# Three of twelve projections with tokens on partitions and split weights, in a convolutional decoder layer on eight cores

### Which function is being tuned?

```python
def mixer_layer(h, buf_a, buf_b, norm_g, w_in, ...):
    z = rmsnorm(h, norm_g)
    proj = jnp.einsum('btd,de->bte', z, w_in)            # D = 1024, nine blocks of 1024 columns
    a_val, a_glu, a_gate, b_h, b_c, b_b, b_gate, m_a, m_b = jnp.split(proj, SPLIT_IDX, axis=-1)
    u_a = a_val * jax.nn.sigmoid(a_glu)
    c_a, new_buf_a = causal_dwconv(buf_a, u_a, conv_a_w)     # 31 taps
    c_a = layernorm(c_a + conv_a_b, ln_a_g, ln_a_b)
    y_a = jax.nn.silu(c_a) * jax.nn.silu(a_gate)
    u_b = b_c * b_h
    c_b, new_buf_b = causal_dwconv(buf_b, u_b, conv_b_w)     # 3 taps
    y_b = b_b * c_b * jax.nn.silu(b_gate)
    merged = (jax.nn.sigmoid(m_a) * jnp.einsum('btc,cd->btd', y_a, w_pa)
              + jax.nn.sigmoid(m_b) * jnp.einsum('btc,cd->btd', y_b, w_pb))
    h = h + jnp.einsum('btd,de->bte', merged, w_out)
    return h, new_buf_a, new_buf_b
# then y = rmsnorm(h, final_norm_g), in float32
```

### What was edited?

Three projections, the a-branch merge gate (`ma`), the a-branch projection (`pa`) and the output projection (`out`), swap their operands: the tokens (128x128) are stationary and 512 weight columns move, in float32r, into a full bank. Each float32 operand is replaced by a high part (ScalarE copies it to float32r) and a low part (the rest, by GpSimd for the weights and VectorE for the tokens), and three products high x high, low x high, high x low are added up. The weights are split in quarters of a chunk (128x1024), with six buffers for either part. The sample token no longer goes through TensorE in these chunks: VectorE multiplies each of the eight 128x512 weight blocks of a chunk by the token's value and adds them up in PSUM, then transposes in blocks of 32, reduces and lets TensorE add the quarters. The `pa` result is turned back to channels on partitions by eight transposes on TensorE before the merge. The final norm now has its sum along the row, by ScalarE's accumulation. The order of the chunks after `mb` is new, with `agate` and `ma`, `pa` and `pb` alternating; the ring has four slots, the tiles four banks, and a slot of a split chunk comes free only when GpSimd has its last low part and VectorE its last sample product. 1 MB more is loaded (x and the final gain, row by row).

```diff
...
+SPLIT = ("ma", "pa", "out")
...
-          ("agate", 0), ("agate", 1), ("ma", 0), ("ma", 1), ("pa", 0), ("pa", 1), ("out", 0), ("out", 1)]
...
-
-TILES = [(kind, PER * half + q) for kind, half in CHUNKS for q in range(PER)]
+          ("bgate", 0), ("bb", 0), ("bgate", 1), ("bb", 1), ("mb", 0), ("mb", 1), ("agate", 0), ("ma", 0),
+          ("agate", 1), ("ma", 1), ("pa", 0), ("pb", 0), ("pa", 1), ("pb", 1), ("out", 0), ("out", 1)]
+SPLITS = [chunk for chunk in CHUNKS if chunk[0] in SPLIT]
...
-BANKS = 5
-SLOTS = 6
+BANKS = 4
+SLOTS = 4
+KQ = K // 4
+PARTS = 6
...
+        w_high, w_low = sb_split("w_high", PARTS, KQ, CW), sb_split("w_low", PARTS, KQ, CW)
...
+        def dot_acc(r):
+
+            return {3: conv_sum[:, CW:2 * CW], 5: conv_sum[:, 0:CW]}.get(r, dot_bank[:, :])
...
                     sp.dma_start(past_s[:, :], past).then_inc(past_in, 16)
                 if c >= SLOTS:
 
-                    sp.wait_ge(tile_done, PER * (c - SLOTS + 1))
-                sp.dma_start(ring[:, c % SLOTS, :, :, :], w_rest[c - 2]).then_inc(w_loaded[c % SLOTS], 16)
+
+                    if CHUNKS[c - SLOTS] in SPLITS:
+                        r = SPLITS.index(CHUNKS[c - SLOTS])
+                        sp.wait_ge(w_low_ready, 4 * r + 4)
+                        sp.wait_ge(dot_step[r % 2], K * (r // 2 + 1))
+                    else:
+                        sp.wait_ge(tile_done, LAST_TILE[c - SLOTS] + 1)
+                sp.dma_start(ring[:, c % SLOTS, :], w_rest[c - 2]).then_inc(w_loaded[c % SLOTS], 16)
+                if CHUNKS[c] == ("pb", 0):
...
+                    sp.dma_start(x_rows, tail_in[0]).then_inc(tail_loaded, 16)
+                    sp.dma_start(gain_rows, tail_in[1]).then_inc(tail_loaded, 16)
...
+            def low_part(n):
+                pool.wait_ge(w_high_ready, n + 1)
+                G.tensor_tensor(w_low[:, n % PARTS, :, :], raw(n), w_high[:, n % PARTS, :, :].bitcast(F32), ALU.subtract)\
+                    .then_inc(w_low_ready, 1)
...
-            for j in range(K):
-                wait_emptied(pool, AT["out", j])
-                G.tensor_tensor(hg[:, j, :], h[:, j, :], const(j, C_FINAL).broadcast_to([P, TS]), ALU.mult)\
-                    .then_inc(hg_ready, 1)
...
+                low_part(n)
+
+            pool.wait_ge(tail_loaded, 32)
...
+            def high_part(n):
+                c = CHUNKS.index(SPLITS[n // 4])
+                if n % 4 == 0:
+                    wait_loaded(act, c)
+                if n >= PARTS:
+
+                    r, q = (n - PARTS) // 4, (n - PARTS) % 4
+                    act.wait_ge(tile_done if q == 3 else part_done, AT[SPLITS[r]] + 1 if q == 3 else 3 * r + q + 1)
+                A.activation(w_high[:, n % PARTS, :, :], raw(n), ACT.Copy).then_inc(w_high_ready, 1)
...
+            HIGH_AFTER = {("mb", 5): (0, 1), ("mb", 6): (2,), ("mb", 7): (3,), ("agate", 3): (4, 5), ("agate", 4): (6, 7),
+                          ("agate", 5): (8, 9), ("pa", 0): (12, 13), ("pb", 0): (14, 15), ("pa", 1): (16, 17), ("pb", 4): (18,),
+                          ("pb", 5): (19,), ("pb", 6): (20,)}
...
+            A.activation(sq0, h[:, columns(0)], ACT.Square, accum_out=h_squares[:, 0:1]).then_inc(h_squared, 1)
...
+            A.activation(root_h[:, :], h_squares[:, 1:2], ACT.Sqrt, scale=1.0 / D, bias=eps_h[:, 0:1]).then_inc(h_root, 1)
...
+            def merge(pair):
+                js, half = slice(2 * pair, 2 * pair + 2), pair // 2
+                dve.wait_ge(rows_turned, half + 1)
+                wait_emptied(dve, AT["pb", 2 * pair + 1])
+                V.tensor_tensor(merged[:, js, :], conv_sum[:, OWN * js.start:OWN * js.stop].rearrange("p (k t) -> p k t", k=2),
+                                mix_b[:, js, 0:OWN], ALU.add).then_inc(merged_ready, 1)
...
+            def sample_product(r, k):
+                kind, _ = SPLITS[r]
+                acc, step = dot_acc(r), dot_step[r % 2]
+                w = raw(4 * r + k // KQ)[:, k % KQ, :]
+                one_token = {"ma": z[:, k, TZ - 1:TZ], "pa": ya[:, k, OWN:TS], "out": merged_s[:, k:k + 1]}[kind]
+                if kind == "out":
+                    dve.wait_ge(merged_s_ready, k // 2 + 1)
+                if kind == "pa" and k % PER == 0:
+                    dve.wait_ge(ya_ready, k // PER + 1)
+                if k == 0:
+                    wait_loaded(dve, CHUNKS.index(SPLITS[r]))
+                    if r:
+                        dve.wait_ge(dot_turn, {1: 1, 2: 2, 3: 2, 4: 4, 5: 4}[r])
+                    V.tensor_scalar(out=acc, in0=w, scalar1=one_token, scalar2=None, op0=ALU.mult).then_inc(step, 1)
+                else:
+                    dve.wait_ge(step, K * (r // 2) + k)
+                    V.scalar_tensor_tensor(out=acc, in0=w, scalar=one_token, in1=acc, op0=ALU.mult, op1=ALU.add).then_inc(step, 1)
+
+            def turn_products(r):
+                dve.wait_ge(dot_step[r % 2], K * (r // 2 + 1))
+                if r:
+                    dve.wait_ge(dot_ready, r)
+                V.transpose(dot_turned[:, :], dot_acc(r)).then_inc(dot_turn, 1)
...
+            def add_products(r):
+                dve.wait_ge(dot_turn, r + 1)
+                if r > 1:
+                    dve.wait_ge(sample_summed, r - 1)
+                V.tensor_reduce(dot_part[:, r % 2, :], dot_turned[:, :].rearrange("p (b i) -> p b i", i=SQ), AX.X, ALU.add)\
+                    .then_inc(dot_ready, 1)
...
+                if (kind, j) == ("ma", 1):
+                    for k in range(6):
+                        sample_product(2, k)
+                        sample_product(3, k)
+                if (kind, j) == ("pa", 0):
+                    for k in (6, 7):
+                        sample_product(2, k)
+                        sample_product(3, k)
+                    turn_products(2)
+                if (kind, j) == ("pb", 0):
...
+            def split_chunk(t):
+                kind, half = TILES[t]
+                r = SPLITS.index((kind, half))
+                wait_emptied(pe, t - BANKS)
+                high, low, low_ready, per_low = {"ma": (st_z, st_z_low, z_low, PER), "pa": (st_ya, st_ya_low, ya_low, PER),
+                                                 "out": (st_z, st_z_low, m_low, 2)}[kind]
+                for k in range(K):
+                    n = 4 * r + k // KQ
+                    if half == 0 and k % per_low == 0:
+                        pe.wait_ge(low_ready, k // per_low + 1)
+                    if k % KQ == 0:
+                        pe.wait_ge(w_low_ready, n + 1)
+                    for i, (rows, w) in enumerate(((high, w_high), (low, w_high), (high, w_low))):
+                        last = T.matmul(psum(t), rows[:, k, :], w[:, n % PARTS, k % KQ, :],
+                                        start=(k == 0 and i == 0), stop=(k == K - 1 and i == 2))
+                    if k % KQ == KQ - 1 and k < K - 1:
+                        last.then_inc(part_done, 1)
+                last.then_inc(tile_done, 1)
...
+            def sum_sample(r):
+                pe.wait_ge(dot_ready, r + 1)
+                T.matmul(sample_sum[:, SQS * r:SQS * (r + 1)], quarters[:, :], dot_part[:, r % 2, :], start=True, stop=True)\
+                    .then_inc(sample_summed, 1)
...
+            def turn(half):
+
+                wait_emptied(pe, AT["pa", half])
+                pe.wait_ge(c_added, 1)
+                if half:
+                    pe.wait_ge(dot_turn, 4)
+                for j in range(PER * half, PER * (half + 1)):
+                    last = T.transpose(conv_sum[:, P * j:P * (j + 1)], mix_a[:, P * j:P * (j + 1)], ident[:, :])
+                last.then_inc(rows_turned, 1)
...
+                if (kind, j) == ("pa", 0):
+                    pe.wait_ge(mix_s_ready, QUARTERS)
+                    sum_sample(1)
+                if (kind, j) == ("pb", 2):
+                    pe.wait_ge(mix_s_ready, 2 * QUARTERS)
+                    sum_sample(2)
...
```

More of the change, by code:

```diff
@@ L10 @@
 F32 = mybir.dt.float32
+F32R = mybir.dt.float32r
 CORES = 8
@@ L130, in psum, with plain, raw, columns @@
         def psum(t):
-            return bank[t % BANKS][:, 0:width(t)]
+            return bank[t % BANKS][:, 0:CW if TILES[t][0] in SPLIT else width(t)]
+        def plain(slot):
+            return ring[:, slot, :].rearrange("p (q k n) -> p q k n", q=PER, k=K)
+        def raw(n):
+            c = CHUNKS.index(SPLITS[n // 4])
+            return ring[:, c % SLOTS, :].rearrange("p (k n) -> p k n", k=K)[:, KQ * (n % 4):KQ * (n % 4 + 1), :]
+        def columns(half):
+            return slice(CW * half, CW * (half + 1))
+        def tiles_of(half):
+            return slice(PER * half, PER * (half + 1))
+        def dot_acc(r):
+            return {3: conv_sum[:, CW:2 * CW], 5: conv_sum[:, 0:CW]}.get(r, dot_bank[:, :])
+        def sample_quarter(r, s, n=1):
+            return sample_sum[SQ * s:SQ * (s + 1), SQS * r + s:SQS * (r + n):QUARTERS]
+        def quarter(a, s, cols):
+            return a[SQ * s:SQ * (s + 1), cols]
```

(137 more changed lines are left out.)

207 lines of the change are left out of this document (143 added, 64 removed).

### Where does the old version spend its time?

The page is one execution under the profiler, slowest core; times in us unless marked ns, Lnnn a source line. Parts: engine busy times, 40 slices in busy tenths (PEclk is TensorE's granted clock), DMA queues, the critical chain, the costliest instruction groups (busy, mean ns, idle before and its releaser), DMA issues.

```text
span 197.4 us, 3704 instructions; the slowest of 8 cores (194.9 to 197.4 us)
## 1 busy us (share of the span) xinstructions
PE 182.4 (92%) x1546; PEld 182.0 (92%) x1546; DVE 106.5 (54%) x356; ACT 34.4 (17%) x86; POOL 10.8 (5%) x30
## 2 busy tenths in 40 slices
PE   0399999999999999999999999999999999999960
PEld 0399999999999999999999999999999999999950
DVE  0616189579979999999689801543100003321133
ACT  3203101101100301101301110433343130001120
POOL 0000000000000000301100000000000000004422
PEclk9999999999999999999999999999999999999997
DMA  6899999999999999999999999999999940000002
GB/s 155 206 346 320 339 322 319 334 319 359 299 342 329 335 332 324 335 325 326 335 322 340 340 329 345 319 342 332 332 325 342 342 173 3 0 0 3 0 0 107
DMA packets 4912, 52.30 MB, mean 265 GB/s; under 512 B 544, under 2 KB 800, under 8 KB 1824
## 3 DMA queue, kind: packets, MB, share of 16 engines
q1 hardware_dynamic: 4608, 51.54, 79.4%
q10 hardware_dynamic: 288, 0.53, 0.7%
HBM read 51.27 MB, written 0.79 MB: 264 GB/s over the span
## 4 chain that ended last, share of the span: by engine, by line
PE 92%; DMA 4%; DVE 1%; DVEq 0%; ACT 0%; SPq 0%; issue 0%
PE bank L430 92%; DMA ring<-w_first 4%; PE stat L407 1%; DVE rinv_h L395 0%; DVEq L61 0%; DVE h L399 0%; ACT root_h L243 0%; SPq L142 0%; ACT sq L241 0%; DVE h L342 0%
## 5 line engine op out<-in xcount | busy, mean ns | idle before, releaser
L430 PE MATMUL bank<-z,ring 128*128 128x129 f32 (+2 forms) x1088 | 126.5, 279 | 0.0
L430 PEld LDWEIGHTS bank<-z,ring 128*128 128x128 f32 x1088 | 126.4, 191 | 0.0
L287 DVE SCALAR_TENSOR_TENSOR conv_sum<-ua,cst,conv_sum 128x128 f32<-128x128 f32 x232 | 62.0, 348 | 0.0
L430 PE MATMUL bank<-xg,ring 128*128 128x159 f32 x64 | 12.1, 361 | 8.2 <-DMA ring<-w_first 8.2
L430 PEld LDWEIGHTS bank<-xg,ring 128*128 128x128 f32 x64 | 11.7, 242 | 8.2 <-DMA ring<-w_first 8.2
L430 PE MATMUL bank<-gate_b,ring 128*128 128x129 f32 x128 | 14.8, 274 | 0.0
L338 DVE TENSOR_TENSOR mix_a<-bank,mix_a 128x129 f32<-128x129 f32 x8 | 2.3, 293 | 22.8 <-PE bank L430 22.8
L430 PEld LDWEIGHTS bank<-gate_b,ring 128*128 128x128 f32 x128 | 14.6, 191 | 0.0
L430 PE MATMUL bank<-conv_a,ring 128*128 128x129 f32 x128 | 14.5, 274 | 0.0
L430 PE MATMUL bank<-merged,ring 128*128 128x129 f32 x128 | 14.5, 274 | 0.0
L430 PEld LDWEIGHTS bank<-conv_a,ring 128*128 128x128 f32 x128 | 14.4, 191 | 0.0
(11 more groups left out here) (70 smaller groups left out, 72.6 us busy)
## 6 DMA issues: line engine op xcount, KB each, us to landing
ring<-w_rest SPq DMA_DIRECT2D x22, 2048.0 KB, 24.4
ring<-w_first SPq DMA_DIRECT2D x4, 512.0 KB, 10.1
ring<-w_second SPq DMA_DIRECT2D x2, 1024.0 KB, 15.1
x<-x_t SPq DMA_DIRECT2D x1, 640.0 KB, 5.9
y_t<-h SPq DMA_DIRECT2D x1, 258.0 KB, 2.9
y_t<-h ACTq DMA_DIRECT2D x1, 258.0 KB, 3.0
state_t<-state ACTq DMA_DIRECT2D x1, 256.0 KB, 12.9
cst<-consts SPq DMA_DIRECT2D x1, 152.0 KB, 13.6
```

Source lines behind the costliest of these rows:

```text
L287: V.scalar_tensor_tensor(out=out, in0=u, scalar=const(j, C_WA + i), in1=acc, op0=ALU.mult, op1=ALU.add).then_inc(conv_step, 1)
L430: last = T.matmul(psum(t), ring[:, c % SLOTS, q, k, :], src[:, k, src.shape[2] - width(t):], start=(k == 0), stop=(k == K - 1))
```

### How long did it take before?

| | us |
|---|---|
| median of 3 runs (lowest, highest) | 198.96 (198.28, 199.22) |
| the profiled execution: its own time | 199.2 |
| the profiled execution: span of the slowest core | 197.4 |
| TensorE matmul busy in the span | 182.4 (92%) |
| VectorE busy | 106.5 (54%) |
| ScalarE busy | 34.4 (17%) |
| GpSimd busy | 10.8 (5%) |

### What was expected?

TensorE's products were taken to set the time, the rest being whether the helpers keep up. 199 - 13.8 (split halves) + 2 (transposes, sums, small products) + 5 (stand) + 1 (end) = about 193 us, between 186 and 202.

### Did it help?

Slower: a run takes 5.5% more time than it did.

The kernel after takes 210.17 us (median of 4 runs, 209.69 to 213.13), before 199.03 us: ratio 1.0551, 95% interval 1.0522 to 1.058, so 5.5% slower. Medians here are over all executions; ratios and intervals leave out slow executions (one group of cores at a lower granted clock, or over 1.5% above the fastest of the same kernel). The first answer is the page of the kernel after: busy time, the tenths per slice (now 5.2 us), and the chain that ended last.

What follows compares the result with a forecast made beforehand.

Steps and rivals of the forecast that it cites:

- TensorE sets the time in the changed stretch: Whole kernel: TensorE is busy without a gap from the first weights to the end, so its products set the time.
- Six split halves save 13.8 us, at 0.213 us a product: Split projections: 24 products of 512 columns make a half 5.1 us instead of about 7.4; six save 13.8 us.
- The sample sums and transposes: TensorE's added work: transposes, sample sums and small products give back about 2 us of the saving.
- One stand of 5 us, at the first turn of the a-projection's result, as VectorE's products wait for the second half's weights: First pa turn: both halves' products precede emptying pa's first bank and wait for the second half's load; TensorE stands 5 us.
- GpSimd's low parts fit at 2.5 us and are the likeliest way to a slower kernel at 3.2 us: 24 low parts fit about 60 us at 2.5 us each; at 3.2 us, 77 us, kernel about 203; slower overall 0.16.
- VectorE nearly full, 0.7 us a sample product: Changed stretch of about 60 us: 48 products, transposes and reductions some 42 us, plus some 17 us of other VectorE work.
- The end keeps its length or grows by 1 us: Last product to end of span: 6.8 us, kept or grown by about 1 us for the sample token's chain.

### Why was the prediction wrong?

The change was forecast to win 6 us (193 us, at most 202) and lost 11 (210.17 us). The main cause: TensorE and VectorE work in order, and the change put waits for late work ahead of work that was ready. TensorE stood three times, 10.7 us in all, for VectorE's reduced sample products (4.7 us ahead of the a-projection, 3.6 us at the third tile of the b-projection, 2.4 us ahead of the second output half), and after each stand it ran for 3.4 to 5.8 us at the half clock, 1.2 GHz (the granted clock over the 4 us behind each is 0.50, 0.50 and 0.57), which cost another 6.3 us. With the same work, three sample sums later in TensorE's order, ScalarE's sigmoid of one of them later as well, and the sample products of the two a-projection halves one after the other on VectorE, the kernel took 199.14 us, ratio 1.0009 (0.999 to 1.0029) to the kernel before: the order is worth the whole loss.

Point by point:

- *TensorE sets the time in the changed stretch.* Right for the kernel before. After the change it is TensorE's waits that set it: 10.9 us of stands in the 83 us of the changed stretch, where it had not stood at all.
- *Six split halves save 13.8 us, at 0.213 us a product.* Mis-sized. A product of 512 float32r columns took 0.233 us at full clock (24 in 5.60 us), and the plain half is 7.15 us, so the saving was 9.3 us. The forecast was 4.5 us too high here: 3.0 us by the split half (5.1 against 5.60 us) and 1.5 by the plain half (7.4 against 7.15 us). The sample sums and transposes themselves cost about 2 us, as forecast; the waits for what the sums read were put at nothing.
- *One stand of 5 us, at the first turn of the a-projection's result, as VectorE's products wait for the second half's weights.* This is the step that failed: it counted one stand where there were three, 10.9 us of stands with the short one for a low part, and priced no half clock behind them. What was foreseen was half right. VectorE did stand 2.7 us at the first product of the second half. But it had emptied the a-projection's first bank by 160.1 us, before TensorE had finished the two tiles ahead of the turn; what TensorE stood 3.6 us for was the sum of the first half's sample products, reduced only at 164.1 us and placed just ahead of the turn. Changing only VectorE's order there brought the time to 202.07 us, ratio 1.0129 (1.0076 to 1.0182). Each sum of sample products in TensorE's order had to be compared with the time at which VectorE could have it ready. In the trace the one ahead of the a-projection hangs on ScalarE, which ended the gate at 143.9 us, after a sigmoid of 32x4 elements with a table load of 1.28 us on either side; no run moved this sigmoid (the one that was moved reads a later sum).
- *The half clock after a stand* was no term of the sum and cost 6.3 us. With idle products in place of the stands the clock stayed at 1.00 behind the first and the third, and the time fell to 206.65 us, by 3.5 us, about what the half clock had cost behind those two; behind the second, which was still a stand of 2.65 us, it fell to 0.50 again. In the kernel before TensorE never stood between the first weights and the output projection's end, so its page could only show a full clock. The Trainium skill, in TensorE: Matmul & The Clock Gate, Part 1, says "the default state is throttled, and activity releases the throttle"; the trace agrees, with 0.50 behind each of the three stands. By that rule a stand has to be priced with the stretch behind it: here 10.7 us of waiting became 17 us.
- *GpSimd's low parts fit at 2.5 us and are the likeliest way to a slower kernel at 3.2 us.* The price was right, 2.41 us each, and as the main danger it was the wrong choice: TensorE never waited for a low part of the weights in the changed kernel. The stands hid such waits; with only the three sums later in TensorE's order they came to 2.9 us. With the sums later and 42 of the 48 sample products left out as well the kernel took 195.17 us, ratio 0.9825 (0.9807 to 0.9844), with 2.4 us of waits for low parts. So the splitting as such does pay, 3.5 us, though not the 9.3 us of its arithmetic.
- *VectorE nearly full, 0.7 us a sample product.* The work was right: 0.75 us a product, and 61 us busy in the changed stretch, forecast 59. Spread over 83 us that is 74%. Its load did less harm than its order: in the better order the 42 products cost about 4 us (199.14 against 195.17 us), and that with ring slots that come free sooner without them.
- *The end keeps its length or grows by 1 us.* It became 1.2 us shorter: from the last product of the output projection to the end of the span 6.5 us, 7.7 before.

The sum with measured terms is 199 - 9.3 + 2 + 10.9 + 6.3 - 1.2 = 207.7 us; 2.5 us stay unassigned, 1.1 of them in the changed stretch. The range of 186 to 202 us failed because every stand but one, and the clock behind them, was priced at nothing. With all three orders better (the sums, the sigmoid, VectorE's products) the change still brings no gain: TensorE then waits 2.8 us for low parts of the weights, 2.2 us for VectorE to empty the a-projection's banks, 1.3 us for a sum and 1.2 us for low parts of the tokens, 7.5 us together, which eats up the 9.3 us saved less the 2 us of sums and turns. Whether a fifth ring slot, or loading the 1 MB of x and gain at another time, would take some of it away wasn't tried.

### What carries over to other kernels?

When work moves off the busiest engine to helpers, list each wait in that engine's order with the time at which the helper can have the thing ready, in the helper's own order and with its own waits for loads. Place a wait behind all work that is ready without it. Price a stand of TensorE of several microseconds together with the stretch at the half clock behind it. And when an engine works through two streams in turns, ask which of them may still be waiting for a load: it holds up the other, and the ring slot that the other occupies.

### What did the runs show of the hardware?

- Two-input operations of VectorE on SBUF slow down while GpSimd works: the gating of 128x516 took 696 ns before the change and 1207 ns on average in the changed kernel (1.47 us for the one at 144 us, beside GpSimd's low parts); the 128x1032 product with the reciprocal took 1233 and 2072 ns. Products with the accumulator in PSUM kept 0.75 us. The Trainium skill, in GPSIMD Engine Reference, section 1 (Specifications), lists the SBUF interfaces as shared with VectorE, with contention for instructions with two SBUF inputs; the traces agree. No run takes GpSimd's work away, but one kernel shows the same instructions with and without it. In the changed kernel the low part of the tokens, 128x512, took 0.68 us twice at 59 us, with GpSimd idle, and 1.60 and 1.42 us at 133 and 147 us, with GpSimd at low parts of the weights. That of 128x256 took 0.41 to 0.43 us three times with GpSimd idle and 1.16 us at 185 us with GpSimd at work.
- The length of a stand alone doesn't tell whether the clock falls. In one execution with only VectorE's order changed, two cores each stood 1.7 us ahead of the second output half; on one the granted clock stayed at 1.00, on the other it fell to 0.50 some 1.3 us after the stand.
- The same kernel can fall in two groups of cores without any difference in work: with only the three sums later in TensorE's order, four cores took about 198 us and four 203 to 205 us. Between the fastest and the slowest core 2.4 us of the 7.1 us were there before the a-projection, 1.2 of them from the first weights. Most of the rest came in at a load that landed later: it let VectorE stand for 5.3 instead of 1.8 us, and TensorE for 4.9 instead of 1.4 us, and behind that the clock was 0.50 on the slow core and 1.00 on the fast one.
